# The down stage's bf16 low parts: one VectorE operation for the four tiles of a group, in place of two

## The chip, the cores and the metric

The kernel runs on one core of a Trainium2 chip. The metric is the device time of one execution in microseconds (us); the median of several runs stands for a kernel.

## The reference

Two encoder layers over 512 tokens of 1024 features; each ends with a product-key retrieval of experts. This case is about the last step of that retrieval, the sum over the chosen rows of `expert_v`:

```python
def peer(h, w_query, sub_keys, expert_u, expert_v):
    ...                                  # scores, top 16 of 128^2 experts for each of 8 heads
        gate = jax.nn.softmax(c_val, axis=-1)
        act = jax.nn.gelu(jnp.einsum('thkd,td->thk', expert_u[expert], xb).astype(jnp.float32))
        coef = (gate * act).astype(xb.dtype)
        return jnp.einsum('thk,thkd->td', coef, expert_v[expert])
```

All is float32.

## The kernel before

For the first 128 tokens the kernel gathers the rows of the chosen experts (GpSimd's indirect DMAs, 512 KB each, five buffers) and VectorE works them up: `dots` for u (L1278) and `sums` for v (L1287). For the other 384 tokens it is dense: it multiplies with all 16384 experts, 128 tiles of 128 experts by 1024 features, and makes the coefficients of those not chosen zero. The up stage streams `expert_u`, the **down stage** streams `expert_v`; both run once per layer (`peer(0)`, `peer(1)`).

To keep float32's precision with bf16 products, a tile is split in two: ScalarE writes `hi`, the bf16 of the raw float32 tile (`split_hi`, L786), VectorE writes `lo`, the raw tile less `hi`, in bf16 (`split_two`, L1247, 128x2048 for two tiles; `split_lo`, L1239, 128x1024 for one). The coefficients are split likewise: `chi` by ScalarE (`high`, L856), `clo` by VectorE (`low`, L1441). TensorE then forms chi x hi, chi x lo and clo x hi (`products`, L2090).

The tiles go in groups of four (`TPG`), 32 groups (`NG`) in a stage. `raw`, the landing buffer, holds two groups, `hi` and `lo` hold eight tiles (`RING`), so also two groups. No planner orders the work; every engine runs its list in the order in which it is written, and semaphores join them:

- SyncE loads the next group of v, 2 MB, into `raw` once all `hi` and `lo` of the group that used that half are written (`stream_load`, L455 to L457); then, once `low(k)` is done, gates and h for a later group (L471, L488).
- ScalarE, in its loop over k (L881): `high(k)`, which waits until VectorE's `scale(k)` is done (`cf_ready`), then the four `hi` of group k+1. Each of these waits until TensorE has used the tile eight before it in the ring, that is, the same tile of group k-1 (`tile_used`).
- VectorE, in its loop over k (L1460): `scale(k)` (L1432 and twice L1436: h times gate), one `sums`, `low(k)`, which waits for `high(k)`; then the low parts of group k+1; then four `sums`. While k is below `HG_GROUP` = 4 there are `dots` instead of `sums`, and at k = 4 a small product (L1478) stands ahead of the first sums. The sums end in iteration 29, which has one and three.
- TensorE, group k: waits for `clo` of the group (L2107, `clo_ready`), then for each tile for `hi_ready` and `lo_ready`, and makes 72 matmuls of 512 columns; `tile_used` counts a tile when its last matmul is done.

`hi_ready` and `lo_ready` count single tiles: `split_hi` adds 1, `split_two` adds 2. In the loop over k `ahead(n)` does nothing for an even n and calls `split_two` for the pair at an odd n, so that a group takes two operations: the first waits until two tiles are converted, the second until four are.

Of the kernel before, what the change touches and what calls it, by code (L numbers as in the profile page):

```python
# [12 lines left out]
ALU = mybir.AluOpType  # L13
# [25 lines left out]
NK = 128  # L39
REL = 640  # L40
TPG = 4
NG = NK // TPG
STREAM = 2 * NK
RING = 8
# [45 lines left out]
def build(nc, x_d, cols_d, const_d, hot_d, relb_d, wmix_d, wz_d, wg2_d, wq_d, u_d, ur0_d, ur1_d, v0_d, v1_d,  # L90
# [8 lines left out]
    with ExitStack() as ctx:  # L99
# [3 lines left out]
        def sem(name):  # L103
            return ctx.enter_context(nc.semaphore(name))
# [38 lines left out]
        def view(at, *shape):  # L143
            n = int(np.prod(shape))
            v = arena[:, at:at + n]
            if len(shape) == 1:
                return v
            names = "abcde"[:len(shape)]
            return v.rearrange(f"p ({' '.join(names)}) -> p {' '.join(names)}", **dict(zip(names[1:], shape[1:])))

        def viewb(at, *shape):
            n = int(np.prod(shape)) // 2
            v = arena[:, at:at + n].bitcast(BF16)
            names = "abcde"[:len(shape)]
            return v.rearrange(f"p ({' '.join(names)}) -> p {' '.join(names)}", **dict(zip(names[1:], shape[1:])))
# [4 lines left out]
        raw = [view(A_RAW + 4096 * s, TPG, D) for s in range(2)]  # L160
        rawf = [view(A_RAW + 4096 * s, TPG * D) for s in range(2)]
        wblk = [view(A_RAW + 4096 * s, KD, 512) for s in range(2)]
        hi = viewb(A_HI, RING, D)
        lo = viewb(A_LO, RING, D)
# [181 lines left out]
        raw_in = [sem(f"raw_in{s}") for s in range(2)]  # L346
        hi_ready = sem("hi_ready")
        lo_ready = sem("lo_ready")
# [559 lines left out]
        def _(dve):  # L908
# [322 lines left out]
            def arrival(L, n):  # L1231
                return 16 * (16 * 2 * L + n // RING + 1 - (L + 1) * (n % RING == 0))

            def split_lo(n, s, first):

                if first is not None:
                    dve.wait_ge(raw_in[s // TPG], first)
                dve.wait_ge(hi_ready, n + 1)
                dve.tensor_tensor(lo[:, s], raw[s // TPG][:, s % TPG], hi[:, s], ALU.subtract).then_inc(lo_ready, 1)  # L1239

            def split_two(n, s, first):

                if first is not None:
                    dve.wait_ge(raw_in[s // TPG], first)
                dve.wait_ge(hi_ready, n + 2)
                at = slice(s % TPG, s % TPG + 2)
                dve.tensor_tensor(lo[:, s:s + 2], raw[s // TPG][:, at], hi[:, s:s + 2], ALU.subtract).then_inc(lo_ready, 2)  # L1247

            def peer(L):
                T0, G0 = STREAM * L, 2 * NG * L  # L1250
                def ahead(n):
                    if n < AHEAD:
                        if n < TPG:
                            dve.wait_ge(first_in[n], 16 * (L + 1))
                        split_lo(T0 + n, n % RING, arrival(L, n) if n == TPG else None)
                    elif n % 2:
                        n -= 1
                        split_two(T0 + n, n % RING, arrival(L, n) if n % TPG == 0 else None)
# [15 lines left out]
                def dots(count):  # L1274
                    for _ in range(count):
                        if taken[0] < P:
                            row, g = taken_in()
                            dve.tensor_tensor_reduce(row, row, xg, 1.0, 0.0, ALU.mult, ALU.add,  # L1278
                                                     hg[:, g:g + 1]).then_inc(gat_free, 1)
                            if taken[0] == P:  # L1280
                                dve.drain().then_inc(hg_ready, 1)

                def sums(count):
                    for _ in range(count):
                        if taken[0] < 2 * P:
                            row, g = taken_in()
                            dve.scalar_tensor_tensor(x[:, 0], row, cf[:, g:g + 1], x[:, 0], ALU.mult, ALU.add).then_inc(gat_free, 1)  # L1287
                            dve.drain()
# [134 lines left out]
                def scale(k):  # L1423


                    s, g = k % 2, (k + NG - 2) % NG
                    if k < 2:
                        dve.wait_ge(gelu_done, NK * L + TPG * (g + 1) + 2)
                    dve.wait_ge(gh_in[s], (32 * (NG // 2) - 16) * L + 16 + 32 * (k // 2))
                    h4 = hst[s].rearrange("p q (c t) -> p q c t", t=CHK)  # L1430
                    early = h4[:, :, 0:NST]
                    dve.tensor_tensor(early, early, gr[s].rearrange("p c q t -> p q c t"), ALU.mult)  # L1432
                    dve.wait_ge(g_read, NB * (L + 1) + 2)
                    for c in range(2):
                        late = h4[:, :, NST + c]
                        dve.tensor_tensor(late, late, gst[c][:, g].rearrange("p (q t) -> p q t", q=TPG), ALU.mult)  # L1436
                    dve.drain().then_inc(cf_ready, 1)  # L1437

                def low(k):
                    dve.wait_ge(chi_ready, NG * L + k + 1)  # L1440
                    dve.tensor_tensor(clo[k % 2], hst[k % 2], chi[k % 2], ALU.subtract).then_inc(clo_ready, 1)  # L1441
# [18 lines left out]
                for k in range(NG):  # L1460
                    if k > 1:
                        scale(k)
                        if k > HG_GROUP:
                            sums(1)
                        else:
                            dots(1)
                        low(k)
                    if 0 < k < NG - 1:
                        for q in range(TPG):
                            ahead(NK + TPG * (k + 1) + q)  # L1470
                    if k < HG_GROUP:
                        dots(4 if k else 3)
                    else:
                        if k == HG_GROUP:
                            assert taken[0] == P
                            dve.wait_ge(x_back, 16 * TT * (L + 1))
                            dve.wait_ge(hg_act, L + 1)
                            dve.tensor_tensor(cf, hg, gt[:, 0], ALU.mult)  # L1478
                            dve.drain()
                        sums(4)  # L1480
# [46 lines left out]

            mixer0()
            peer(0)
            mixer1()  # L1530
            peer(1)


# [686 lines left out]
```

## Time and profile before

| | |
|---|---|
| median of 3 runs | 2790.33 us (2786.88 to 2799.26) |
| profiled execution | 2784.39 us |
| span of its trace | 2782.6 us |
| busy, of the span | TensorE 99%, VectorE 85%, ScalarE 39%, GpSimd 27% |
| HBM traffic | 281 GB/s over the span |

The span goes from the first to the last instruction of the profiled execution. A busy share is an average over the whole kernel; the down stages take some 1000 of its 2783 us (895 to 1403 and 2275 to 2770).

### The profile page before, as it was taken

Reading aid. Unit: us, or ns where it says so; the run is one execution under the profiler, and the core shown is the slowest. Engines: PE = TensorE matmul, PEld = TensorE weight load, DVE = VectorE, ACT = ScalarE, POOL = GpSimd, SP = SyncE. Lnnn points to the kernel's source line nnn. Section 1 sums busy time; section 2 is a strip of 40 time slices with the busy share of each in tenths; the row PEclk is TensorE's granted clock in tenths of the full one; section 3 lists DMA queues with packets and bytes.
Section 4 is the critical chain, followed back from the end, with each engine's and each line's share of the span. In section 5 each row is a group of like instructions: output and inputs, shape, how many; then the busy total and the mean of one; then the engine's idle time right before and its main releaser. Section 6 shows DMA issues by size and latency. Waiting matters only on the chain.

```text
span 2782.6 us, 40826 instructions
## 1 busy us (share of the span) xinstructions
PE 2745.1 (99%) x15202; PEld 1611.3 (58%) x15298; DVE 2355.9 (85%) x4000; ACT 1080.1 (39%) x1426; POOL 759.7 (27%) x519
## 2 busy tenths in 40 slices
PE   9999999999999999999999999999999999999999
PEld 5455666666666444444467776666666664444444
DVE  6955899997998899999753578999889988999996
ACT  2163333334555333333343443333345543333333
POOL 0000222222323454545100002222222334545450
PEclk9999999999999999999999999999999999999999
DMA  4213677768999999999612246767689999999993
GB/s 162 91 51 140 251 264 267 273 212 308 353 354 349 384 390 396 400 400 390 264 35 91 80 185 243 286 259 265 249 305 346 363 358 382 396 394 404 391 398 149
DMA packets 216248, 784.48 MB, mean 282 GB/s; under 512 B 14740, under 2 KB 101272, under 8 KB 196152
## 3 DMA queue, kind: packets, MB, share of 16 engines
q1 hardware_dynamic: 50352, 421.08, 39.4%
q0 software_dynamic: 73728, 268.47, 25.1%
q10 hardware_dynamic: 92040, 93.33, 10.0%
q8 instruction: 67, 1.10, 0.2%
q14 instruction: 61, 0.50, 0.0%
HBM read 686.09 MB, written 96.73 MB: 281 GB/s over the span
## 4 chain that ended last, share of the span: by engine, by line
PE 58%; issue 12%; DVE 11%; PEld 8%; DVEq 4%; ACT 3%; DMA 2%; PEldq 1%; POOL 0%; ACTq 0%; SPq 0%
PE ps L2013 12%; PE ps L2015 12%; PE ps L2014 12%; PEld ps L2090 8%; DVE x_res L1287 3%; DVE arena L1247 3%; PE ps L2090 2%; PE ps L1978 2%; DVE arena L1051 2%; ACT arena L786 2%; PE ps L1970 2%; PE ps L1986 2%; PE ps L1667 2%; PE ps L2071 2%; PE ps L2072 2%
## 5 line engine op out<-in xcount | busy, mean ns | idle before, releaser
L2090 PE MATMUL ps<-arena 128*128 128x512 bf16 x4488 | 985.3, 379 | 9.5 <-DVE arena L1441 4.3
L536 POOL DMA_INDIRECT arena<-in_ur,arena x256 | 361.4, 1412 | 1502.5 <-DVE arena L1278 884.5
L2090 PEld LDWEIGHTS ps<-arena 128*128 128x128 bf16 x4584 | 448.2, 98 | 545.7 <-issue 4.4
L2013 PE MATMUL ps<-xnh,arena 128*128 128x384 bf16 x2048 | 667.5, 326 | 3.9 <-DVE arena L1239 3.9
L2015 PE MATMUL ps<-xnh,arena 128*128 128x384 bf16 x2048 | 667.5, 326 | 0.0
L2014 PE MATMUL ps<-xnl,arena 128*128 128x384 bf16 x2048 | 667.5, 326 | 0.0
L1247 DVE TENSOR_TENSOR arena<-arena 128x2048 bf16<-128x2048 f32 x250 | 571.3, 2290 | 72.0 <-ACT arena L786 66.0
L786 ACT ACTIVATE arena<-arena 128x1024 bf16<-128x1024 f32 x512 | 524.4, 1048 | 75.3 <-PE ps L2090 34.5
L536 POOL DMA_INDIRECT arena<-in_v,arena x256 | 396.6, 1549 | 405.6 <-DVE x_res L1287 343.8
L1287 DVE SCALAR_TENSOR_TENSOR x_res<-arena,x_res 128x1024 f32<-128x1024 f32 x256 | 328.6, 1283 | 20.7 <-issue 0.4
L820 ACT ACTIVATE arena<-ps 128x384 f32<-128x384 f32 x256 | 125.5, 490 | 515.9 <-PE ps L2015 515.8
L1278 DVE CUSTOM_DVE_ANT_0 arena<-arena 128x1024 f32<-128x1024 f32 x256 | 306.6, 1219 | 21.1 <-DMA arena<-in_ur,arena 20.3
L856 ACT ACTIVATE arena<-arena 128x1536 bf16<-128x1536 f32 x64 | 94.9, 1483 | 584.9 <-DVEq L1437 584.9
L2015 PEld LDWEIGHTS ps<-xnh,arena 128*128 128x128 bf16 x2048 | 200.2, 98 | 132.5
L2013 PEld LDWEIGHTS ps<-xnh,arena 128*128 128x128 bf16 x2048 | 200.0, 98 | 131.8 <-issue 7.9
L2014 PEld LDWEIGHTS ps<-xnl,arena 128*128 128x128 bf16 x2048 | 200.2, 98 | 124.0
L1441 DVE TENSOR_TENSOR arena<-arena 128x1536 bf16<-128x1536 f32 x64 | 112.5, 1759 | 21.7 <-ACT arena L856 21.7
L1420 DVE TENSOR_TENSOR arena<-arena 128x2048 bf16<-128x2048 bf16 x96 | 117.7, 1226 | 7.1
L1417 DVE TENSOR_TENSOR arena<-iota,arena 128x2048 bf16<-128x2048 bf16 x96 | 117.1, 1220 | 0.0
L1970 PE MATMUL ps<-x_hi,wq_hi 128*128 128x512 f32 (+1 forms) x288 | 102.1, 375 | 0.0
L588 ACT ACTIVATE arena<-ps 128x512 f32<-128x512 f32 x49 | 29.1, 596 | 186.2 <-PE ps L1579 87.8
L1432 DVE TENSOR_TENSOR arena<-arena 128x1280 f32<-128x1280 f32 x64 | 95.4, 1491 | 5.1
(262 smaller groups left out, 2787.1 us busy)
## 6 DMA issues: line engine op xcount, KB each, us to landing
arena<-in_v SPq DMA_DIRECT2D x64, 2048.0 KB, 10.2
arena<-in_u SPq DMA_DIRECT2D x62, 2048.0 KB, 10.3
h_scratch<-arena ACTq DMA_DIRECT2D x60, 768.0 KB
arena<-h_scratch SPq DMA_DIRECT2D x60, 768.0 KB, 8.5
arena<-gate_scratch SPq DMA_DIRECT2D x64, 640.0 KB, 6.9
arena<-in_wmix SPq DMA_DIRECT2D x14, 2048.0 KB, 7.9
gate_scratch<-xnT ACTq DMA_DIRECT2D x10, 2048.0 KB
gate_scratch<-arena ACTq DMA_DIRECT2D x10, 2048.0 KB
```

The source lines that it names most:

```text
L536: pool.indirect_dma_start(ring[n % NBUF], None, ur_d[L] if g < P else vr_d[L], at).then_inc(gat_in[n % NBUF], 16)
L786: act.activation(hi[:, s], raw[s // TPG][:, s % TPG], ACT.Copy).then_inc(hi_ready, 1)
L820: act.activation(hst[c % 2][:, n % TPG], ps[:, n % 2, 0:TD], ACT.Gelu_apprx_tanh).then_inc(gelu_done, 1)
L1247: dve.tensor_tensor(lo[:, s:s + 2], raw[s // TPG][:, at], hi[:, s:s + 2], ALU.subtract).then_inc(lo_ready, 2)
L1278: dve.tensor_tensor_reduce(row, row, xg, 1.0, 0.0, ALU.mult, ALU.add, hg[:, g:g + 1]).then_inc(gat_free, 1)
L1287: dve.scalar_tensor_tensor(x[:, 0], row, cf[:, g:g + 1], x[:, 0], ALU.mult, ALU.add).then_inc(gat_free, 1)
L1420: dve.tensor_tensor(rows[:, 0:2], rows[:, 1:2].to_broadcast([P, 2, BT // 2, P, 2]), shares, ALU.mult).then_inc(oh_ready, 1)
L1970: pe.matmul(ps[:, 2 + s, at], wq_hi[h][:, kd, cols_at], x_hi[:, kd, at], start=kd == 0, stop=False)
L2013: pe.matmul(ps[:, j % 2, 0:TD], uh, xnh[:, kd], start=kd == 0, stop=False)
L2014: pe.matmul(ps[:, j % 2, 0:TD], uh, xnl[:, kd], start=False, stop=False)
L2015: last = pe.matmul(ps[:, j % 2, 0:TD], ul, xnh[:, kd], start=False, stop=kd == KD - 1)
L2090: last = pe.matmul(ps[:, 2 + 2 * tt + dh], c, v[:, TPG * s + q, dh * 512:(dh + 1) * 512], start=start and c is ch and v is hi, stop=stop a ...
```

## The change

In iterations k = 1 to 30 of VectorE's loop, the four calls of `ahead`, which issue two operations of 128x2048, are replaced by one call of a new function, which issues one of 128x4096. It waits for the arrival of the raw group and until `hi_ready` counts all four tiles, and adds 4 to `lo_ready` at its end. The two groups that are split ahead of the loop stay as they were, and so does the up stage.

```diff
+            def split_four(n, first):
+
+                s = n % RING
+                dve.wait_ge(raw_in[s // TPG], first)
+                dve.wait_ge(hi_ready, n + TPG)
+                dve.tensor_tensor(lo[:, s:s + TPG], raw[s // TPG], hi[:, s:s + TPG], ALU.subtract).then_inc(lo_ready, TPG)
+
             def peer(L):
 ...
                     if 0 < k < NG - 1:
-                        for q in range(TPG):
-                            ahead(NK + TPG * (k + 1) + q)
+                        split_four(T0 + NK + TPG * (k + 1), arrival(L, NK + TPG * (k + 1)))
                     if k < HG_GROUP:
                         dots(4 if k else 3)
```

## Rows read from the trace of the kernel before

**Rows 1.** The page's first part: busy time, share of the span, instructions.

```profile
PE 2745.1 (99%) x15202; PEld 1611.3 (58%) x15298; DVE 2355.9 (85%) x4000; ACT 1080.1 (39%) x1426; POOL 759.7 (27%) x519
```

**Rows 2.** Busy time by stretch, instructions, granted clock, DMA share, GB/s.

```profile
core 0: us, PE busy (x) PEld busy (x) DVE busy (x) ACT busy (x) POOL busy (x), PEclk, DMA share, GB/s
...
980.00:1360.00 380.00, 378.10 (x1726) 172.31 (x1761) 356.90 (x269) 130.74 (x122) 182.86 (x119) 1.00 0.99 393
...
130.00:140.00 10.00, 8.48 (x34) 3.98 (x33) 8.63 (x31) 5.86 (x19) 0.00 (x0) 1.00 0.17 74
```

**Rows 3.** Timeline of ScalarE: last conversions of groups (start, duration, instruction, idle time before).

```profile
949.37 1.06 ACT L786 ACTIVATE arena<-arena 128x1024 bf16<-128x1024 f32 x1 [0.81 <-PE ps L2090]
...
964.91 1.06 ACT L786 ACTIVATE arena<-arena 128x1024 bf16<-128x1024 f32 x1 [1.09 <-PE ps L2090]
...
1058.15 1.06 ACT L786 ACTIVATE arena<-arena 128x1024 bf16<-128x1024 f32 x1 [0.39 <-PE ps L2090]
...
1368.95 1.06 ACT L786 ACTIVATE arena<-arena 128x1024 bf16<-128x1024 f32 x1 [1.76 <-PE ps L2090]
...
2340.74 1.06 ACT L786 ACTIVATE arena<-arena 128x1024 bf16<-128x1024 f32 x1 [1.09 <-PE ps L2090]
...
2744.78 1.06 ACT L786 ACTIVATE arena<-arena 128x1024 bf16<-128x1024 f32 x1 [1.76 <-PE ps L2090]
```

**Rows 4.** Timeline of VectorE, iteration 5 of layer 0.

```profile
974.53 1.49 DVE L1432 TENSOR_TENSOR arena<-arena 128x1280 f32<-128x1280 f32 x1
...
978.00 1.76 DVE L1441 TENSOR_TENSOR arena<-arena 128x1536 bf16<-128x1536 f32 x1 [0.17 <-ACT arena L856]
979.99 4.49 DVE L1247 TENSOR_TENSOR arena<-arena 128x2048 bf16<-128x2048 f32 x2 [0.23 <-ACT arena L786]
984.40 5.41 DVE L1287 SCALAR_TENSOR_TENSOR x_res<-arena,x_res 128x1024 f32<-128x1024 f32 x4
989.90 1.49 DVE L1432 TENSOR_TENSOR arena<-arena 128x1280 f32<-128x1280 f32 x1
```

**Rows 5.** Timeline of ScalarE, iteration 5 of layer 0.

```profile
976.49 1.48 ACT L856 ACTIVATE arena<-arena 128x1536 bf16<-128x1536 f32 x1 [10.32 <-DVEq L1437]
977.88 3.88 ACT L786 ACTIVATE arena<-arena 128x1024 bf16<-128x1024 f32 x4
```

**Rows 6.** Timeline of VectorE, a later iteration of layer 0.

```profile
1056.94 4.66 DVE L1247 TENSOR_TENSOR arena<-arena 128x2048 bf16<-128x2048 f32 x2 [0.23 <-ACT arena L786]
1061.52 5.41 DVE L1287 SCALAR_TENSOR_TENSOR x_res<-arena,x_res 128x1024 f32<-128x1024 f32 x4
```

**Rows 7.** VectorE's low parts by line: duration in ns, least/median/most, and tile shape.

```profile
L1239 DVE TENSOR_TENSOR arena<-arena x12: 1216/1218/1221, 260.9 to 1643.9; 128x1024 bf16<-128x1024 f32 x12
...
L1247 DVE TENSOR_TENSOR arena<-arena x50: 2284/2293/2294, 980.0 to 1354.6; 128x2048 bf16<-128x2048 f32 x50
```

**Rows 8.** Timeline of VectorE, iterations 2 to 4 of layer 0.

```profile
930.47 1.23 DVE L1278 CUSTOM_DVE_ANT_0 arena<-arena 128x1024 f32<-128x1024 f32 x1 [5.28 <-DMA arena<-in_ur,arena]
...
931.62 1.76 DVE L1441 TENSOR_TENSOR arena<-arena 128x1536 bf16<-128x1536 f32 x1
...
950.53 2.29 DVE L1247 TENSOR_TENSOR arena<-arena 128x2048 bf16<-128x2048 f32 x1 [0.49 <-ACT arena L786]
...
957.54 1.49 DVE L1432 TENSOR_TENSOR arena<-arena 128x1280 f32<-128x1280 f32 x1
...
968.63 0.28 DVE L1478 TENSOR_TENSOR arena<-arena 128x128 f32<-128x128 f32 x1
```

**Rows 9.** Timeline of TensorE: the start of group 2 of layer 0.

```profile
933.63 2.54 PE L2090 MATMUL ps<-arena 128*128 128x512 bf16 x10 [2.78 <-DVE arena L1441]
```

**Rows 10.** Timeline of VectorE: the last sums of layer 0, in iteration 29.

```profile
1356.78 4.03 DVE L1287 SCALAR_TENSOR_TENSOR x_res<-arena,x_res 128x1024 f32<-128x1024 f32 x3
```

**Rows 11.** DMA issues in 1000 to 1360 us: KB each, median us to landing.

```profile
arena<-in_v SPq DMA_DIRECT2D x23, 2048.0 KB, 10.1
...
arena<-in_v,arena POOLq DMA_INDIRECT x113, 9.1
```

## The prediction

> **What bounds the kernel now.** I read the page first: TensorE is busy for 99% of the span, VectorE for 85% [rows 1]. An average hides what happens in the stage that is edited, so the second view is the one by stretches: in the steady part of layer 0's down stage TensorE is busy 378.1 of 380 us at a granted clock of 1.00, and VectorE 356.9 of 380 [rows 2]. TensorE sets the pace, and VectorE has little to spare. The third view is the timeline, engine by engine. I call one pass of the loop over k an iteration, and D its start, VectorE's first scale (L1432); D1 to D30 are those of the iterations with that k. ScalarE's last conversion starts when TensorE frees its slot: 964.91 and 1368.95 for k=4 and k=30, 404.04 us for 26 groups [rows 3], so 15.54 us is a group of TensorE. Layer 1 has the same 404.04 (2340.74 and 2744.78) [rows 3].
>
> Within an iteration the order matters more than the sums. VectorE does scale(k), one sum, low(k), the low parts of group k+1, four sums. ScalarE waits for scale(k), converts the coefficients (L856), and only then does the four conversions (hi) of group k+1 (L786). In iteration 5, before VectorE has run so far ahead that TensorE's slots hold ScalarE back, this stands open: D5 = 974.53, L856 starts 976.49, the first hi 977.88, all four take 3.88 and end at 981.76; VectorE has finished low(5) at 979.76 and starts the first pair at 979.99, when two hi's are done; D6 = 989.90 [rows 4, 5]. That is 15.37 us, just under TensorE's 15.54. The first pair covers the last two hi's: it runs until 982.28, and they end at 981.76. From about 1050 us on VectorE is ahead: the last hi starts at 1058.15, and the second pair follows it without loss: together they take 4.66 [rows 3, 6].
>
> **The change part by part.** It replaces two operations of 128x2048 by one of 128x4096 in 30 iterations of each layer (k = 1 to 30), 60 in all, and makes the one wait for the fourth hi where the first pair waited for the second.
>
> The operation: no row shows 128x4096. 128x1024 takes 1.218 and 128x2048 2.293 us [rows 7], so 1.075 per 1024 and 0.143 fixed; four parts and one fixed part make 4.44. Bounds: 4.30 without any fixed part, 4.66 as the late pairs take together [rows 6]. I take 4.44, on the line through the two rows. It saves 0.14 us an iteration.
>
> [...] The two rows show a fixed part of 0.143 us. [...]
>
> The wait: VectorE now stands idle from the end of low(k) to the end of the fourth hi. Queued behind it on VectorE are the four sums and scale(k+1); for scale(k+1) ScalarE's next L856 and, behind that in its queue, the next four hi's wait. So the delay returns to its own origin: it is a closed loop of VectorE and ScalarE. By [rows 4, 5], from D: 1.96 to the start of L856; 1.39 to the first hi; 3.88 for the four; 0.10 until VectorE starts (in iteration 3 the last hi starts at 949.37, takes 1.06, and the second pair starts at 950.53 [rows 3, 8]); 4.44 for the operation; the next starts 0.08 before its row ends (979.99 + 4.49 against 984.40); 5.50 for four sums to the next D. Sum 1.96 + 1.39 + 3.88 + 0.10 + 4.44 - 0.08 + 5.50 = **17.19 us**, against 15.54 for TensorE: 1.65 us longer per iteration. The 0.10 has a spread: zero on one side, 0.45 on the other (iteration 4, layer 0: the hi that starts at 964.91 ends at 965.97, the pair's successor L1478 starts at 968.63, which is 2.29 - 0.08 after the pair [rows 3, 8]). TensorE's slots don't hold the hi's in this loop, since TensorE is then the late one: it frees the last slot as it starts group k, before the last hi is up.
>
> Run-in, layer 0. In iteration 1 the new operation ends about 2 us later than the pairs did, and that is hidden by iteration 2's wait of 5.28 us for a gather: its dot runs at 930.47, low(2) from 931.62 to 933.38, and TensorE itself waits 2.78 us, until 933.63 [rows 8, 9]. In iteration 3 the hi's wait for TensorE's slot: the new operation starts at 950.53, where the second pair started, and lasts 4.44 instead of 2.29. D4 goes from 957.54 to 959.69. In iteration 4 the fourth hi ends D4 + 7.23 = 966.92; the operation starts at 967.02 and its successor at 971.38; from there to D5 it is 974.53 - 968.63 = 5.90 [rows 4, 8]: D5 = 977.28. Low(5) then ends 5.23 later (979.76 - 974.53), at 982.51, and TensorE starts 0.25 behind it (933.63 against 933.38): 982.76. It would have been free at 933.63 + 3 x 15.54 = 980.25. **2.51 us lost.**
>
> Steady part: D5 to D29 are 24 iterations with four sums: 24 x 1.65 = **39.6 us**. Run-out: iteration 29 has three sums (4.03 against 5.41 [rows 6, 10]), so 15.81 us, 0.27 more than TensorE: **0.3**. After it there are no sums; low(31) comes early, TensorE runs its last group unhindered, and lost time isn't won back. 42.4 us per layer. The hi's of layer 1 stand at the same distances [rows 3], so twice: **84.8 us**.
>
> What moves with it: SP's load of the next group of V waits for all four low parts. It is issued some 2.3 us later in its iteration and lands in 10.1 us [rows 11]; its reader, the first hi two iterations later, comes 2 x 17.19 + 3.35 - 11.8 = 26 us after. Behind it on SP stand the loads of gates and h, which wait for low(k) anyway. POOL's gathers wait for sums, are read five sums (one iteration) later and land in 9.1 us [rows 11]. Both get easier in a longer iteration; I cost them at nothing. Were that cover gone, what a load takes beyond 26 us would add to the iteration.
>
> The profiled execution took 2784.39 us (span 2782.6), the median of the runs is 2790.33, 5.94 above. 2784.39 + 84.8 = 2869.2 profiled, **2875 as a median**.
>
> **The rivals.** A: only TensorE's slots pace the new wait, ScalarE stays ahead. Then the fourth hi ends at 1059.21 [rows 3], the operation runs from 1059.31, its successor starts at 1063.67 instead of 1061.52 [rows 6], and low(k+1) ends 2.15 later than 1056.94 - 0.23 + 15.54 = 1072.25: 1074.40, TensorE 1074.65. It was free at about 1058.15 + 15.54 - 0.20 = 1073.49: 1.16 us lost. That chain spans the stall of two successive groups, so 0.58 a group: 25 x 2 x 0.58 = 29 us, 2819. For it: these late iterations are indeed slot-paced. Against it: each delay of VectorE delays scale, L856 and all four hi's, and ScalarE needs 7.23 us from D where low(k) needs 5.23.
>
> B: not slower. The hi's are done when VectorE comes to them, the wait costs nothing, and the fixed part remains saved, hidden behind TensorE: 0 to 8.6 us less, 2782 to 2790. It decides at one point: the end of the fourth hi against the end of low(k). It needs the 2.00 us between them (981.76 - 979.76) to vanish, or VectorE to have 1.65 us an iteration to spare; it has 15.54 - 15.37 = 0.17. That the one operation is carried out as before, in two halves each released by its own wait, would give the same time; the single wait speaks against it.
>
> [...]
>
> **How the numbers follow.** Forecast 0.84, A 0.07, B 0.04 with 0.02 for two halves, C 0.02, a gain by something unseen 0.01. The forecast's own bounds, over 50 iterations: operation 4.30 to 4.66, -7 to +11; start of it 0 to 0.45 instead of 0.10, -5 to +17; and the runs lie 3 below to 9 above their median. Not all at once, that is 2860 to 2905. I widen it down to 2845, towards A, and leave A and C out. 0.5% is 14 us, about what a measurement of this kernel can tell from no change; A, C and the forecast are slower by more, B lies within. Slower 0.93, same 0.06, faster 0.01.
>
> **What would show it.** Right: one L1247 of 128x4096 near 4.44 us, its idle time before it near 2.1 us and ended by ScalarE's L786; ScalarE's fourth hi directly behind the third; iterations 17.2 us apart; TensorE idle some 1.65 us ahead of a group, ended by L1441; TensorE's busy time and clock unchanged. A would show a hi that still waits for TensorE and stalls of about 0.6 a group or 1.2 every other; B iterations of 15.54. Wrong I would be if the four hi's took less than some 2.2 us behind L856, or if VectorE's queue had work ahead of the wait that I have overlooked.

## The result, and the profile after

The changed kernel takes 2878.88 us (median of 4 runs, 2876.93 to 2879.89) against 2791.65 of the kernel before beside it (2786.88 to 2799.26): ratio 1.032, 95% interval 1.0301 to 1.0339, 87.2 us more. The forecast was 2875 in 2845 to 2905. The profiled execution took 2879.89 us, with a span of 2878.1.

The page's first part, the counterpart of [rows 1], and the stretch of [rows 2]:

```profile
PE 2764.2 (96%) x15202; PEld 1611.0 (56%) x15298; DVE 2346.9 (82%) x3940; ACT 1073.8 (37%) x1426; POOL 763.5 (27%) x519
```

```profile
core 0: us, PE busy (x) PEld busy (x) DVE busy (x) ACT busy (x) POOL busy (x), PEclk, DMA share, GB/s
...
942.00:957.00 15.00, 14.72 (x58) 6.22 (x58) 12.89 (x15) 4.43 (x4) 7.90 (x5) 0.84 0.94 355
980.00:1360.00 380.00, 345.93 (x1556) 154.15 (x1588) 318.12 (x222) 115.92 (x110) 170.78 (x110) 1.00 0.94 356
```

VectorE has 60 fewer instructions and is busy 9.0 us less. But in the same 380 us of the down stage TensorE is now busy 345.93 instead of 378.10 [rows 2], at the same clock, and VectorE 318.12 instead of 356.90: both have become idler, so the loss is waiting, not work. The new operation by its line (duration in ns, least/median/most; what ended VectorE's idle time before it):

```profile
L1254 DVE TENSOR_TENSOR arena<-arena x60: 4419/4425/4427, 923.5 to 2842.1; 128x4096 bf16<-128x4096 f32 x60
its engine sat idle before it (us, times) until:
  ACT arena L786: 128.1, 58
```

It takes 4.425 us, and VectorE stands idle 128.1 us in 58 waits for ScalarE's hi. Iteration 6 of layer 0, VectorE and then ScalarE, answers [rows 4, 5]:

```profile
1005.34 1.49 DVE L1439 TENSOR_TENSOR arena<-arena 128x1280 f32<-128x1280 f32 x1
...
1008.81 1.76 DVE L1448 TENSOR_TENSOR arena<-arena 128x1536 bf16<-128x1536 f32 x1 [0.18 <-ACT arena L856]
1012.69 4.43 DVE L1254 TENSOR_TENSOR arena<-arena 128x4096 bf16<-128x4096 f32 x1 [2.12 <-ACT arena L786]
1017.03 5.41 DVE L1294 SCALAR_TENSOR_TENSOR x_res<-arena,x_res 128x1024 f32<-128x1024 f32 x4
1022.54 1.49 DVE L1439 TENSOR_TENSOR arena<-arena 128x1280 f32<-128x1280 f32 x1
```

```profile
1007.29 1.48 ACT L856 ACTIVATE arena<-arena 128x1536 bf16<-128x1536 f32 x1 [11.93 <-DVEq L1444]
1008.68 3.88 ACT L786 ACTIVATE arena<-arena 128x1024 bf16<-128x1024 f32 x4
1024.50 1.48 ACT L856 ACTIVATE arena<-arena 128x1536 bf16<-128x1536 f32 x1 [11.93 <-DVEq L1444]
```

From scale to scale 17.20 us. ScalarE's four hi's run from 1008.68 to 1012.56 without a gap, VectorE has been idle for 2.12 us and starts at 1012.69; the sums behind it, and with them scale, come late; and ScalarE has stood idle for 11.93 us waiting for just that scale. Each waits for the other once in a turn. TensorE, in the place of [rows 9]:

```profile
1028.01 12.25 PE L2096 MATMUL ps<-arena 128*128 128x512 bf16 x55 [1.48 <-ACT arena L786]
```

and VectorE's low(k) ahead of it:

```profile
1026.01 1.76 DVE L1448 TENSOR_TENSOR arena<-arena 128x1536 bf16<-128x1536 f32 x1 [0.17 <-ACT arena L856]
```

The profile puts TensorE's gap down to L786, but the group that starts here had all its hi's an iteration earlier. It starts 0.24 us after low(k) ends (1027.77), the same distance as in [rows 9].

### The profile page after: what moved, and what is told of

It is laid out like the page before. It is cut to its first block, busy times and chain, and to the rows that moved or that the text cites. A ratio compares the mean times of both kernels' runs of the same rounds, so it can differ in the third digit from the quotient of the medians.

```text
span 2878.1 us, 40706 instructions
## 1 busy us (share of the span) xinstructions
PE 2764.2 (96%) x15202; PEld 1611.0 (56%) x15298; DVE 2346.9 (82%) x3940; ACT 1073.8 (37%) x1426; POOL 763.5 (27%) x519
## 4 chain that ended last, share of the span: by engine, by line
PE 57%; DVE 22%; ACT 8%; DVEq 5%; issue 5%; DMA 2%; PEld 1%; POOL 0%; PEldq 0%; ACTq 0%; SPq 0%
PE ps L2019 11%; PE ps L2021 11%; PE ps L2020 11%; DVE arena L1254 8%; ACT arena L786 7%; DVE x_res L1294 7%; DVE arena L1439 3%; DVEq L1295 2%; PE ps L2096 2%; PE ps L1984 2%; DVE arena L1051 2%; PE ps L1976 2%; PE ps L1992 2%; PE ps L1673 2%; PE ps L2077 2%
## 5 line engine op out<-in xcount | busy, mean ns | idle before, releaser
L2096 PE MATMUL ps<-arena 128*128 128x512 bf16 x4488 | 999.4, 380 | 85.8 <-ACT arena L786 72.8
L786 ACT ACTIVATE arena<-arena 128x1024 bf16<-128x1024 f32 x512 | 518.5, 1046 | 58.4 <-DMA arena<-in_u 26.9
L1254 DVE TENSOR_TENSOR arena<-arena 128x4096 bf16<-128x4096 f32 x60 | 265.5, 4425 | 128.1 <-ACT arena L786 128.1
L856 ACT ACTIVATE arena<-arena 128x1536 bf16<-128x1536 f32 x64 | 94.9, 1484 | 708.5 <-DVEq L1444 708.5
L1247 DVE TENSOR_TENSOR arena<-arena 128x2048 bf16<-128x2048 f32 x130 | 297.3, 2288 | 50.6 <-ACT arena L786 47.7
L1448 DVE TENSOR_TENSOR arena<-arena 128x1536 bf16<-128x1536 f32 x64 | 112.5, 1758 | 22.1 <-ACT arena L856 22.1
L1984 PE MATMUL ps<-x_rest,wq_hi 128*128 128x512 f32 (+1 forms) x288 | 99.6, 367 | 0.0
## 6 DMA issues: line engine op xcount, KB each, us to landing
arena<-in_u SPq DMA_DIRECT2D x62, 2048.0 KB, 10.3
```

Source lines behind the costliest of these rows:

```text
L786: act.activation(hi[:, s], raw[s // TPG][:, s % TPG], ACT.Copy).then_inc(hi_ready, 1)
L1254: dve.tensor_tensor(lo[:, s:s + TPG], raw[s // TPG], hi[:, s:s + TPG], ALU.subtract).then_inc(lo_ready, TPG)
L1984: last = pe.matmul(bank, wq_hi[h][:, kd, cols_at], x_rest[:, tiles, kd], start=False, stop=stop and kd == KD - 1)
L2096: last = pe.matmul(ps[:, 2 + 2 * tt + dh], c, v[:, TPG * s + q, dh * 512:(dh + 1) * 512], start=start and c is ch and v is hi, stop=stop a ...
```

## The experiments

Two theories are set against each other. **Loop**: VectorE's wait for ScalarE's fourth hi and ScalarE's wait for VectorE's next scale form a closed loop of 17.2 us, slower than TensorE's 15.54. **Operation**: the long operation, or what it keeps from others (the raw buffer, GpSimd), costs by itself. In between stands the first rival of the prediction, TensorE's slots alone. Each iteration can be read off ScalarE's timeline at the start of L856, so the runs are compared by three numbers: the time, the 24 iterations from L856 of k = 5 to that of k = 29, and the run-in from k = 1 to k = 5 (us; layer 0, layer 1; differences of two starts each). 24 of TensorE's 15.54 are 373 us; a value below that says that VectorE and ScalarE ran ahead of TensorE there, and then the time tells TensorE's pace:

| kernel | median | ratio to before, 95% | 24 iterations | run-in |
|---|---|---|---|---|
| before | 2791.65 | | 372.20, 372.55 | 70.04, 68.46 |
| changed | 2878.88 | 1.0301 to 1.0339 | 412.84, 413.20 | 76.72, 72.65 |
| two operations, one wait | 2875.95 | 1.0270 to 1.0322 | 415.59, 414.51 | 71.97, 71.62 |
| three tiles and one | 2828.17 | 1.0097 to 1.0147 | 392.91, 391.85 | 70.54, 68.87 |
| two hi's early, one operation | 2831.53 | 1.0110 to 1.0160 | 387.16, 386.89 | 77.17, 74.88 |
| two hi's early, pairs | 2791.84 | 1.0005 to 1.0028 | 372.22, 372.56 | 72.44, 70.21 |
| sums first, one operation | 2833.64 | 1.0113 to 1.0166 | 395.31, 390.21 | 73.41, 73.40 |
| sums first, no gathers of v | 2793.68 | 1.0012 to 1.0031 | 368.61, 368.60 | 73.39, 73.50 |
| sums first, pairs | 2789.76 | 0.9994 to 1.0016 | 366.70, 370.23 | 71.39, 71.00 |
| pairs until k = 4 | 2871.18 | 1.0287 to 1.0315 | 413.26, 413.73 | 71.28, 68.68 |

The kernel before had 2791.65 us beside the changed one; 2792.79 beside "two operations, one wait", "three tiles and one" and the two with one operation in another order ("two hi's early", "sums first"); 2788.45 beside the other four.

**The wait without the operation.** In the new function:

```diff
                 dve.wait_ge(hi_ready, n + TPG)
-                dve.tensor_tensor(lo[:, s:s + TPG], raw[s // TPG], hi[:, s:s + TPG], ALU.subtract).then_inc(lo_ready, TPG)
+                for q in range(0, TPG, 2):
+                    dve.tensor_tensor(lo[:, s + q:s + q + 2], raw[s // TPG][:, q:q + 2], hi[:, s + q:s + q + 2],
+                                      ALU.subtract).then_inc(lo_ready, 2)
```

> Two operations of 128x2048 as before the change, but both behind the one wait for the fourth hi. Theory (closed loop: VectorE waits for ScalarE's fourth hi, ScalarE's next coefficients and hi's wait for VectorE): the loop is that of the changed kernel, 17.20 us an iteration, plus the fixed part that comes back, 0.14: 17.34, so 24 x 2 x 0.14 = 7 us above the changed kernel's 2878.9: about 2886. Rival (the operation of four tiles is itself what costs, by its length or by what it holds up): back to the kernel before, 2791.6, or at most 2800.

Measured 2875.95, the loss of the changed kernel with the operations of the kernel before. VectorE, one iteration:

```profile
1119.45 1.49 DVE L1441 TENSOR_TENSOR arena<-arena 128x1280 f32<-128x1280 f32 x1
...
1126.81 4.49 DVE L1255 TENSOR_TENSOR arena<-arena 128x2048 bf16<-128x2048 f32 x2 [2.13 <-ACT arena L786]
...
1136.72 1.49 DVE L1441 TENSOR_TENSOR arena<-arena 128x1280 f32<-128x1280 f32 x1
```

A row with x2 joins the two operations. There are the same 2.13 us of waiting and 17.27 us an iteration. So in the steady part the wait is the whole loss. The size of the fixed part was expected too high: the pair takes 4.49 against 4.43, so the merge is worth 0.06 to 0.07 us, not 0.14; two operations in a row overlap by 0.08. That makes 3 us in the whole kernel, less than the runs scatter, and in fact this kernel was 2.9 us below the changed one, not above: its run-in is shorter by 4.8 and 1.0 us, and there the operation has a part, as the section on the prediction shows.

**Half of the wait.** One operation of three tiles, one of one:

```diff
-                dve.wait_ge(hi_ready, n + TPG)
-                dve.tensor_tensor(lo[:, s:s + TPG], raw[s // TPG], hi[:, s:s + TPG], ALU.subtract).then_inc(lo_ready, TPG)
+                for a, b in ((0, 3), (3, TPG)):
+                    dve.wait_ge(hi_ready, n + b)
+                    dve.tensor_tensor(lo[:, s + a:s + b], raw[s // TPG][:, a:b], hi[:, s + a:s + b],
+                                      ALU.subtract).then_inc(lo_ready, b - a)
```

> Two operations, one of three tiles behind a wait for the third hi, one of one tile behind a wait for the fourth. Theory: from D 1.96 + 1.39 + 2.93 + 0.10 to the start, 3.37 + 1.22 - 0.16 for the two, 5.50 for the sums: 16.31 us an iteration, 0.77 above TensorE's 15.54, half of what the changed kernel loses: 24 x 0.77 + 1.5 of run-in, twice: 40 us, about 2831. Rival (TensorE's slots alone set the fourth hi; no loop): the first operation covers the fourth hi as the first pair did, 2791.

Measured 2828.17 against 2831 expected. VectorE:

```profile
1110.11 1.49 DVE L1441 TENSOR_TENSOR arena<-arena 128x1280 f32<-128x1280 f32 x1
...
1116.53 4.49 DVE L1255 TENSOR_TENSOR arena<-arena 128x3072 bf16<-128x3072 f32 x2 [1.18 <-ACT arena L786]
...
1126.44 1.49 DVE L1441 TENSOR_TENSOR arena<-arena 128x1280 f32<-128x1280 f32 x1
```

16.33 us an iteration (16.31 expected); the idle time falls from 2.12 to 1.18, one hi less, and the loss with it, to 35.4 us above its kernel before. The loop obeys the hi that is waited for, one step at a time.

**Opening the loop at ScalarE.** ScalarE converts two tiles of the next group before it waits for scale:

```diff
+                    if 0 < k < NG - 1:
+                        for q in range(2):
+                            ahead(NK + TPG * (k + 1) + q)
                     if k:
                         high(k)
                     if k + 1 < NG:
-                        for q in range(AHEAD - TPG if k == 0 else 0, TPG):
+                        for q in range(2, TPG):
                             ahead(NK + TPG * (k + 1) + q)
```

> The changed kernel, with ScalarE's first two hi's of group k+1 put ahead of its L856 of iteration k, where it stands idle for some 10 us. Theory: the loop of VectorE and ScalarE falls to 1.96 + 1.39 + 1.94 + 0.10 + 4.36 + 5.50 = 15.25 us, below TensorE's 15.54, and what is left is the pace of TensorE's slots: the fourth hi ends 1.06 us after TensorE frees its slot, low(k+1) comes 1.2 us too late for TensorE, shared by two groups: 0.58 a group, 25 x 2 x 0.58 = 29 us above the kernel before, about 2820. Rival one (the order of ScalarE's queue has no part in it, the operation or its wait costs what it costs): 2879 as the changed kernel. Rival two (the slots cost nothing either): 2791.

Measured 2831.53. The steady part lost 14.96 and 14.34 us a layer against before; 0.58 an iteration, 13.9 for 24 of them, was expected. VectorE shows the pattern of TensorE's slots: iterations of 16.69 and 15.56 in turn, on average 16.12:

```profile
1102.38 1.49 DVE L1442 TENSOR_TENSOR arena<-arena 128x1280 f32<-128x1280 f32 x1
...
1109.22 4.42 DVE L1257 TENSOR_TENSOR arena<-arena 128x4096 bf16<-128x4096 f32 x1 [1.61 <-ACT arena L786]
...
1119.07 1.49 DVE L1442 TENSOR_TENSOR arena<-arena 128x1280 f32<-128x1280 f32 x1
...
1124.79 4.42 DVE L1257 TENSOR_TENSOR arena<-arena 128x4096 bf16<-128x4096 f32 x1 [0.48 <-ACT arena L786]
...
1134.63 1.49 DVE L1442 TENSOR_TENSOR arena<-arena 128x1280 f32<-128x1280 f32 x1
```

The first of the two waits is for a fourth hi that itself waited for TensorE's slot, and TensorE (its products are L2099 here, low is L1451) stands idle once in two groups, 144 matmuls:

```profile
1108.04 1.06 ACT L786 ACTIVATE arena<-arena 128x1024 bf16<-128x1024 f32 x1 [1.27 <-PE ps L2099]
```

```profile
1060.06 31.25 PE L2099 MATMUL ps<-arena 128*128 128x512 bf16 x144 [0.99 <-DVE arena L1451]
1092.30 1.89 PE L2099 MATMUL ps<-arena 128*128 128x512 bf16 x8 [0.98 <-DVE arena L1451]
```

Two groups take 32.24 us, 1.16 more than 2 x 15.54, as the prediction's first rival had it. So the first rival of the prediction is a real mechanism with the price that was worked out; in the changed kernel it is hidden behind the longer loop. The median came 11 us above the 2820 expected, because the run-in is longer too: from k = 0 to 5 it takes 9.2 and 8.5 us more than before, of which the changed kernel, without moved hi's, has 6.7 and 4.2. The control has the same order of ScalarE with the two operations:

```diff
-                        split_four(T0 + NK + TPG * (k + 1), arrival(L, NK + TPG * (k + 1)))
+                        for q in range(TPG):
+                            ahead(NK + TPG * (k + 1) + q)
```

> The kernel before (two operations), with ScalarE's first two hi's put ahead of its L856, as in the run of that order with one operation. Theory: with pairs the second pair alone waits for the fourth hi, low(k+1) then comes 14.4 us after TensorE frees its slot, below 15.54, so the 24 iterations return to 372 to 373 us (386.9 with the one operation); the run-in keeps the 9 us that the moved hi's cost in iterations 1 and 2 of each layer: 2792 + 18 = 2810 at most. Rival (the changed order of ScalarE's queue, not the wait of the one operation, costs the 14.5 us of the steady part): 2830.

Measured 2791.84, 24 iterations of 372.22 and 372.56: ScalarE's order by itself costs nothing there. From k = 0 to 5 the run-in grew by 4.5 and 3.8 us (2.4 and 1.8 of it from k = 1), half of the 9 expected; the other half went with the one operation.

**Covering the wait at VectorE.** The four sums (and dots) go ahead of the operation:

```diff
-                    if 0 < k < NG - 1:
-                        split_four(T0 + NK + TPG * (k + 1), arrival(L, NK + TPG * (k + 1)))
                     if k < HG_GROUP:
                         dots(4 if k else 3)
-                    else:
+                    elif k > HG_GROUP:
+                        sums(4)
+                    if 0 < k < NG - 1:
+                        split_four(T0 + NK + TPG * (k + 1), arrival(L, NK + TPG * (k + 1)))
 ...
```

At k = 4 the operation stays ahead of L1478 and the sums.

> The changed kernel, with VectorE's four sums (and dots) of an iteration put ahead of the one operation of four tiles instead of behind it; the operation and its wait are the same. Theory: VectorE reaches the wait 5.23 + 5.42 = 10.7 us after D, when the fourth hi (7.23 after D, or 1.1 after TensorE frees the slot) is long up, the wait ends at once, and an iteration of VectorE is 15.1 us: TensorE sets the pace with 15.54 again: 2784 to 2797, the kernel before within 0.3%. Rival (the operation of four, or the later release of the raw buffer, costs by itself): at least 2830, since the buffer is now given free 3 to 5 us later still.

Measured 2833.64: the expectation failed. It was right that the wait for ScalarE ends at once, and undisturbed iterations take 15.09 us. But others take up to 17.57. VectorE, one such iteration, and GpSimd in the same time:

```profile
1103.97 4.43 DVE L1254 TENSOR_TENSOR arena<-arena 128x4096 bf16<-128x4096 f32 x1 [0.19 <-issue]
...
1113.45 4.03 DVE L1294 SCALAR_TENSOR_TENSOR x_res<-arena,x_res 128x1024 f32<-128x1024 f32 x3
1119.89 1.28 DVE L1294 SCALAR_TENSOR_TENSOR x_res<-arena,x_res 128x1024 f32<-128x1024 f32 x1 [2.41 <-DMA arena<-in_v,arena]
```

```profile
1102.51 0.94 POOL L536 DMA_INDIRECT arena<-in_v,arena  x1 [0.30 <-issue]
1104.05 5.15 POOL L536 DMA_INDIRECT arena<-in_v,arena  x1 [0.60 <-DVE x_res L1294]
```

The fourth sum waits 2.41 us for its gather. The issue of that gather on GpSimd, in the 380 us of the kernel before 0.96 to 2.48 us, took 5.15: it began 0.08 us after VectorE's operation (1103.97) and ended at 1109.20, 0.80 after it (1108.40). All 49 issues of this run that began 0.08 to 1.2 us after the start of the one operation ended 0.81 us after its end; the 26 that were under way when it started, or that began within 0.04 us after that, ended within 1.0 us of its start. And in that time SyncE, which loads v once the operation is done, has got ahead of the gather:

```profile
1108.62 0.33 SPq L457 DMA_DIRECT2D arena<-in_v  x1
```

The hold alone does not make the wait. Of the 45 gathers of v that were held for more than 4 us, all issued some 0.6 us behind a load of v, 31 landed 9.0 to 10.8 us after their issue, and their sums waited 0.7 to 2.6 us; the 14 that landed within 8.6 us cost 0.3 us at most. A new wait had taken the place of the old one, and it began with the length of the operation. Two runs take it apart. First the same kernel without the gathers of v (the same in layer 1, and the sums don't wait for a gather):

```diff
-            for g in range(2 * P):
+            for g in range(P):
                 gather(0, g)
 ...
```

> The order with the four sums first and the one operation, without the gathers of v: GpSimd issues those of u alone, and the sums work up what the buffers hold (the sum for the first 128 tokens is left out in this way, its 256 operations stay). Theory (the wait is covered, and what that order lost was lost to late gathers): VectorE's iteration is 15.1 us, TensorE's 15.54 sets the pace: 24 iterations in 372 to 373 us, 2784 to 2797. Rival (the one operation, or the later release of the raw buffer, costs by itself): as with the gathers, 390 to 395 us and 2820 to 2834.

Measured 2793.68. TensorE is back at its pace with one operation per group, the same late release of the raw buffer, and no gather:

```profile
980.00:1360.00 380.00, 376.28 (x1717) 171.33 (x1752) 354.13 (x250) 135.11 (x124) 0.00 (x0) 1.00 0.60 229
```

It says that the one operation and its wait cost nothing in the steady part where they are covered; what is left, 5.2 us above its kernel before, goes with a run-in that is 3.4 and 5.0 us longer. Taking the gathers out also takes two fifths of the stage's traffic away (229 GB/s here, 393 in [rows 2]). Whether the one operation made the gathers late, or the traffic by itself, is told by the other run, in which all gathers stay and the one operation is two again (the edit of the control above):

> The order with the four sums first, but with the two operations of the kernel before. In the run with one operation the last gather's issue on GpSimd was held until 0.8 us after VectorE's operation of 4.43 us had ended, and the fourth sum of a later iteration then waited 0.7 to 2.6 us for its gather. If GpSimd is held by a running operation of VectorE and gets its turn between two, the hold falls by 2.2 us and the waits with it: 24 iterations of 15.54 to 15.7, 2792 to 2800. If it is held through both, as the run with one operation: 2834.

Measured 2789.76, no difference from before. GpSimd's last issue of an iteration, and VectorE's pair:

```profile
1112.47 2.17 POOL L536 DMA_INDIRECT arena<-in_v,arena  x1 [0.30 <-issue]
```

```profile
1111.54 4.49 DVE L1247 TENSOR_TENSOR arena<-arena 128x2048 bf16<-128x2048 f32 x2 [0.19 <-issue]
```

```profile
1116.29 0.33 SPq L457 DMA_DIRECT2D arena<-in_v  x1
```

GpSimd's issue ends at 1114.64, 0.81 us after the first of the two operations (1111.54 + 2.29 = 1113.83). So did all 50 issues of this run that began 0.08 to 1.2 us after the start of the first of two operations; none of them lasted until the second had ended. Behind the one operation of 4.43 us it was its end that the issue waited for. The gather is now also 1.65 us ahead of the load of v, and these gathers land in 6.4 us (median) where the held ones took some 10. So the length of the one operation made them late, by the hold and by the place behind the load; how much each of the two has of it in the steady part no run separates. What the two operations gave here was not time on VectorE but a gap.

**The run-in.** Pairs in iterations 1 to 4, the one operation from k = 5:

```diff
-                        split_four(T0 + NK + TPG * (k + 1), arrival(L, NK + TPG * (k + 1)))
+                        if k <= HG_GROUP:
+                            for q in range(TPG):
+                                ahead(NK + TPG * (k + 1) + q)
+                        else:
+                            split_four(T0 + NK + TPG * (k + 1), arrival(L, NK + TPG * (k + 1)))
```

> The changed kernel, but iterations 1 to 4 keep the two operations of the kernel before; the one operation is used from k = 5 on. Theory: the 24 iterations from L856 of k = 5 to that of k = 29 stay at 17.20 us, 412.8 in sum; from k = 1 to 5 the distance goes back to that of before, 70.0 and 68.5 us (76.7 and 72.7 in the changed kernel), with no fall of the clock in group 2: 10.9 us below 2878.9, about 2868. Rival (the longer run-in of the changed kernel is chance, beyond the 2.75 us a layer that were worked out): 5.5 us below, 2873.

Measured 2871.18, between the 2868 and the 2873 of the two theories, and against its own kernel before 82.7 us more instead of 87.2; the times don't tell the two apart. The trace leans to the first: 5.4 and 4.0 us a layer less from k = 1 to 5, with steady iterations unchanged at 17.22 and 17.24. The theory's "no fall of the clock" did not hold: 0.94 and 0.95 in 927 to 942 and 942 to 957 us.

## Why the prediction was right, point by point

- **What bounds the kernel, and the loop.** Right. The sum gave 17.19 us, the trace 17.20 (412.84 / 24); its terms: operation 4.44 against 4.425, idle time before it "near 2.1" against 2.12, fourth hi behind the third without a gap. Steady part forecast 39.6 us a layer, measured, against 24 of TensorE's 15.54, 39.9 and 40.2 (412.84 - 372.96, 413.20 - 372.96).
- **TensorE's gap**: 1.65 forecast, 1.48 in the row; the matmuls of a group cover 15.72 of the 17.20 us in the profile, where the forecast counted 15.54, which makes up the difference. That the profile would name L1441 (now L1448) was wrong; it names L786, and the distance in time shows the releaser.
- **Run-in.** The mis-sized term. Forecast 2.75 us from k = 1 to 5; measured 6.68 and 4.19 (76.72 - 70.04, 72.65 - 68.46). The step that failed is "hidden by iteration 2's wait for a gather": the gather itself came later, since GpSimd's issue of it was held by the one operation of iteration 1. The kernel before issued it in 1.99 us; in the changed kernel the operation, the issue and the dot that waits for the gather, and stands ahead of low(2), are:

```profile
917.62 1.99 POOL L536 DMA_INDIRECT arena<-in_ur,arena  x1 [0.30 <-issue]
```

```profile
923.46 4.42 DVE L1254 TENSOR_TENSOR arena<-arena 128x4096 bf16<-128x4096 f32 x1 [2.23 <-ACT arena L786]
```

```profile
923.58 5.12 POOL L536 DMA_INDIRECT arena<-in_ur,arena  x1 [0.30 <-issue]
```

```profile
938.27 1.23 DVE L1285 CUSTOM_DVE_ANT_0 arena<-arena 128x1024 f32<-128x1024 f32 x1 [4.00 <-DMA arena<-in_ur,arena]
```

  Counted from L856 of k = 0, the issue ended at 29.4 us instead of 27.2 in both layers, and low(2) came 0.88 later in layer 0 and 0.72 in layer 1. With two operations behind the one wait the same issue took 2.99 us and ended at 27.2, and low(2) came 3.5 and 2.1 us earlier than in the changed kernel. (In the kernel before it ended at 27.2 too, but 0.56 us behind the issue of a load of v, and the gather landed 10.8 us later in layer 0; with two operations behind the one wait the load came 1.6 us after it, and the gather landed in 3.9.) In layer 0 TensorE stood idle for 3.66 us instead of 2.78, and the clock, 1.00 in the same place before, fell (0.50 in 940 to 945 us) and was at a mean of 0.84 in 942 to 957 us (the row above): from its start at 941.43 to the next free slot at 959.84 went 18.41 us, where it had been 949.37 - 933.63 = 15.74 [rows 3, 9], so 2.67. That the longer gap brought this fall is not shown: with pairs in this place the clock was at 0.89 in 935 to 950 us after gaps of 2.32 (pairs until k = 4) and 2.44 us (sums first, pairs). The rest, some 0.4, is one gap of VectorE between sums in iteration 4; in layer 1, where the clock stayed at 1.00, 0.72 and such a gap of 0.45 make most of its 1.44. So a fall of the clock, the C of the prediction's chances, cost 2.7 us in one group; gaps of 1.5 us in the steady part left it at 1.00 from 998 to 1360 us.
- **The sum.** The two stages, from L856 of k = 0 to VectorE's first use of the result, are 46.4 and 44.0 us longer: 90.4 against 84.8, and the run-in (3.93 and 1.44 more than forecast, by VectorE's starts) explains most of the difference. The profiled execution lies 95.5 above that of before, 10.7 above the 2869.2 forecast for it. Of that, 6.9 us are lost ahead of the first edited instruction (899.32 against 892.39), in code that is the same; its first 60 us show a granted clock of 0.91 against 1.00. 1.8 came back between the stages. The allowance of 5.94 from profile to median therefore held by luck: the profiled execution of before was a quick one, and that of the changed kernel lies 1.0 above its median. By medians, 87.2 against 84.8.
- **The fixed part.** The prediction took 0.143 us from its two rows [rows 7], 60 x 0.143 = 8.6 us at best, the most that rival B gave. The trace shows that something is saved, 0.06 to 0.07 us an iteration (4.49 against 4.425), less than the 0.14 of the prediction, whose own row had two operations at 4.49 [rows 4]. It stands against a wait of 2.12 us, and where that wait was covered it lay behind TensorE's pace.
- **Costed at nothing.** The load of v and the gathers: right in the steady part of the changed kernel, where no sum waits for a DMA; wrong in its run-in, as just told. (The load of v is issued 12.0 us after D, 10.2 to 10.3 before: 1.8 later, not 2.3; the prediction's own rows give 11.77 against 9.95.) The cover is thin: with the sums first the gathers lost it, and most of 41 us with it (5.2 are left without gathers of v). The prediction had looked at when a gather's buffer comes free and how long it takes to land, not at how long its issue can be held, nor behind which load it then goes out.
- **The rivals.** A is real and is worth 0.58 us a group as soon as the loop is opened; B's condition (the hi's are up when VectorE comes) was made true with the sums first: that gave 2833.64 with the one operation, as the gathers came late, 2793.68 with the one operation and the gathers of v left out, and 2789.76 with pairs. A gain showed in none. C, at 0.02 in the chances and above the forecast's time, needs TensorE's clock to stay low; no run shows that. In the changed kernel its mean is 0.995 of full speed over the span, with 0.50 in 940 to 945 us the lowest of the run-in.

## What to carry to other kernels

Before merging two operations, ask what each half waits for: the first half may be the work that covers the wait of the second. Follow the delay through every queue until it ends or comes back to where it began; when it comes back it is a loop, and its length against the bound engine's period is the answer, however idle each engine looks. Ask also which gaps between operations another engine was living on: here the one operation of 4.43 us held GpSimd's issues until 0.81 us after its end, in the run-in of the changed kernel and, with the sums first, 49 times in 60 operations.

## What the runs showed of the hardware that was not expected

GpSimd's issue of an indirect DMA was held while a tensor_tensor of VectorE ran: with the sums first and one operation, an issue that began 0.08 us after the operation of 4.43 us took 5.15 us and ended 0.80 us after its end, where issues took 0.96 to 2.48 us in the 380 us of the kernel before. It ended 0.81 us after the end of the first of two of 2.29 (sums first, pairs) and, in the kernel before, 0.81 after that of a low(k) of 1.76. The 26 issues of "sums first, one operation" that began before the operation, or within 0.04 us after its start, were not held: they ended within 1.0 us of its start. What the two engines share that makes one wait no run shows.

TensorE's granted clock fell at single gaps in the run-in: with 7.03 us of waiting it was at 0.74 of full speed on average over 942 to 957 us (two hi's early, one operation), after 3.66 us at 0.84 (changed kernel), after 2.65 us at 0.89 (three tiles and one, 927 to 942 us), after 2.32 us at 0.89 (pairs until k = 4, 935 to 950 us); after 2.78 us, in the kernel before, and after 2.26 us, in layer 1 of the changed kernel, it stayed at 1.00. So in these runs the length of a single gap does not tell whether the clock falls. Regular gaps of 1.5 us in 17.2 us left it at 1.00 from 998 to 1360 us; just ahead of that, after a gap of 2.25 us at 993.6, it was at 0.66 in 994 to 999 us.
